# A two-layer decoder step: key weights split beside the first gelu, queries scaled by VectorE into padded rows, spreading product one page later

## What was changed

The split of the key weights moves on GpSimd from behind the zeroing of `qz` to right behind the first gelu's argument. It waits there for `lru_gated`, since the memory of `comb_hi` and `comb_lo` held the recurrence's input `xc`; ScalarE therefore writes one logarithm to `ge` in place of `xc`. VectorE writes the scaled queries into `qz` in two passes of 64 partitions each, and GpSimd's two copies fall away. The spreading product stands behind page 13's products in place of page 12's.

```diff
@@ gpsimd @@
             gelu_argument(0, va)
+            pool.wait_ge(attw_in.sem, attw_in.at(l, 32))
+            pool.sem_inc(waits_passed, 1)
+            pool.wait_ge(lru_gated.sem, lru_gated.at(l, 1))
+            pool.sem_inc(waits_passed, 1)
+            nc.gpsimd.tensor_copy(comb_hi[:, :, :, 32:288], wk_raw[:])
+            pool.drain()
+            nc.gpsimd.tensor_tensor(comb_lo[:, :, :, 32:288], wk_raw[:], f(comb_hi[:, :, :, 32:288]), ALU.subtract).then_inc(wk_ready.sem, 1)
...
             pool.wait_ge(uq_copied.sem, uq_copied.at(l, 6))
             pool.sem_inc(waits_passed, 1)
-            nc.gpsimd.memset(qz[:], 0.0)
-            pool.wait_ge(attw_in.sem, attw_in.at(l, 32))
-            pool.sem_inc(waits_passed, 1)
-            pool.wait_ge(lru_diff.sem, lru_diff.at(l, 1))
-            pool.sem_inc(waits_passed, 1)
-            nc.gpsimd.tensor_copy(comb_hi[:, :, :, 32:288], wk_raw[:])
-            pool.drain()
-            nc.gpsimd.tensor_tensor(comb_lo[:, :, :, 32:288], wk_raw[:], f(comb_hi[:, :, :, 32:288]), ALU.subtract).then_inc(wk_ready.sem, 1)
-            pool.wait_ge(qn_ready.sem, qn_ready.at(l, 1))
-            pool.sem_inc(waits_passed, 1)
-            pool.drain()
-            for r in range(2):
-                rows = slice(64 * r, 64 * r + 64)
-                last = nc.gpsimd.tensor_copy(qz[rows].rearrange("p (j r) t -> p r j t", r=2)[:, r], qn[rows])
-            pool.drain().then_inc(qz_ready.sem, 1)
-
+            nc.gpsimd.memset(qz[:], 0.0).then_inc(q_zeroed.sem, 1)
@@ tensor: sequence @@
-                if tail and p == 12:
+                if tail and p == 13:
                     seq_spread(l, b - 1, 1 - par)
@@ scalar @@
-            A(xc[:], mu[:], ACT.Ln, bias=ones[:, 0:1])
+            act.wait_ge(gelu.sem, gelu.at(l, 1))
+            A(ge[:], mu[:], ACT.Ln, bias=ones[:, 0:1])
@@ vector @@
-            V.tensor_tensor(mu[:], mu[:], xc[:], ALU.subtract).then_inc(lru_diff.sem, 1)
+            V.tensor_tensor(mu[:], mu[:], ge[:], ALU.subtract).then_inc(lru_diff.sem, 1)
...
-            V.scalar_tensor_tensor(qn[:], qn[:], sm(S_GQK), tmp8[:, 4:8, :], ALU.mult, ALU.mult).then_inc(qn_ready.sem, 1)
+            dve.wait_ge(q_zeroed.sem, q_zeroed.at(l, 1))
+            for r in range(2):
+                rows = slice(64 * r, 64 * r + 64)
+                last = V.scalar_tensor_tensor(qz[rows].rearrange("p (j r) t -> p r j t", r=2)[:, r], qn[rows], sm(S_GQK)[rows],
+                                              tmp8[rows, 4:8, :], ALU.mult, ALU.mult)
+            last.then_inc(qn_ready.sem, 1)
```

More of the change, by code:

```diff
@@ L287, in build_program @@
     qpe_ready = Signal("query_rotary_ready", 1)
-    qz_ready = Signal("query_heads_ready", 1)
+    q_zeroed = Signal("query_rows_zeroed", 1)
     qpz_ready = Signal("query_rotary_heads_ready", 1)
@@ L478, in layer @@
             sp.wait_ge(latnew_ready.sem, latnew_ready.at(l, 1))
-            sp.wait_ge(qz_ready.sem, qz_ready.at(l, 1))
+            sp.wait_ge(qn_ready.sem, qn_ready.at(l, 1))
             sp.wait_ge(sgu_y.sem, sgu_y.at(l, 1))
@@ L844, in spatial_and_attention_inputs @@
             pe.wait_ge(attw_in.sem, attw_in.at(l, 32))
-            pe.wait_ge(qz_ready.sem, qz_ready.at(l, 1))
+            pe.wait_ge(qn_ready.sem, qn_ready.at(l, 1))
             for k in range(2):
@@ L1427, in prompt_attention @@
                 if h == 1:
-                    act.wait_ge(qz_ready.sem, qz_ready.at(l, 1))
                     act.wait_ge(qpz_ready.sem, qpz_ready.at(l, 1))
```

## The computation

```python
q = (rms_norm(cq, lp['q_a_norm']) @ lp['w_uq']).reshape(bsz, t, MLA_HEADS, QK_HEAD)
q_nope = rms_norm(q[..., :QK_NOPE], lp['q_nope_norm'])
q_pe = rope(rms_norm(q[..., QK_NOPE:], lp['q_rope_norm']), pos)
# recurrence
log_a = -LRU_C * r * softplus(-lam)
a, mult = exp(log_a), sqrt(-expm1(2.0 * log_a))
b = mult * (i * xc)                      # h = a * h + b
# expand_kv: keys from the latent, normalised per head
kv = (latent @ w_ukv).reshape(..., MLA_HEADS, QK_NOPE + V_HEAD)
k_nope, v = rms_norm(kv[..., :QK_NOPE], k_nope_norm), kv[..., QK_NOPE:]
# attend
s = (q_nope . k_nope + q_pe . k_pe) * ATTN_SCALE
p = softmax(where(mask, s, NEG_INF))
o = p @ v
```

## Baseline

| | before |
|---|---|
| median of 3 runs | 1718.25 us (1716.09 to 1723.1) |
| the profiled execution's own time | 1716.89 us |
| its span | 1715.3 us |
| TensorE matmul busy | 1615.4 us (94%) |
| VectorE busy | 1041.4 us (61%) |
| ScalarE busy | 943.5 us (55%) |
| GpSimd busy | 455.6 us (27%) |
| VectorE, one pass with three operands over 128x1280 (L1792, at 109.22 us) | 1.49 us |
| VectorE, one copy of 128x32 (L1806, at 116.47 us) | 0.18 us |
| VectorE idle before L1627 at 87.08 us | 4.04 us |
| TensorE idle before L978, put down to issue | 8.7 us, 16 times |

### Profiler output for the unedited kernel

One profiled execution on the slowest core, in us unless ns is written; L12 is line 12 of the kernel. 1 busy time (PEld: TensorE's weight loads), 2 busy tenths in 40 slices (PEclk: granted clock), 3 DMA queues, 4 the chain that ended last, 5 costly groups with the idle time before them and its releaser, 6 DMA issues.

```text
span 1715.3 us, 34636 instructions
## 1 busy us (share of the span) xinstructions
PE 1615.4 (94%) x10896; PEld 1539.8 (90%) x10896; DVE 1041.4 (61%) x1555; ACT 943.5 (55%) x1654; POOL 455.6 (27%) x523
## 2 busy tenths in 40 slices
PE   7988999999999989999989789999999999899998
PEld 6865999999999989999978669899999999899998
DVE  5566677778644655554374667777875536555533
ACT  6685777777634444433366847777765343443331
POOL 1033356666620000000011422666666100000000
PEclk9999999999999999999999999999999999999999
DMA  6311354454454434444444113545445444344542
GB/s 229 119 64 50 103 183 146 153 152 136 139 151 135 149 112 147 148 154 151 135 148 131 39 59 118 182 151 154 143 128 168 134 135 155 104 148 149 155 148 104
DMA packets 113795, 232.02 MB, mean 135 GB/s; under 512 B 12801, under 2 KB 78402, under 8 KB 113410
## 3 DMA queue, kind: packets, MB, share of 16 engines
q1 hardware_dynamic: 111458, 222.94, 41.9%
q0 software_dynamic: 2208, 7.51, 1.3%
HBM read 227.93 MB, written 2.46 MB: 134 GB/s over the span
## 4 chain that ended last, share of the span: by engine, by line
PE 69%; DVE 10%; ACT 7%; issue 6%; DVEq 4%; ACTq 2%; POOLq 1%; DMA 1%; POOL 0%
PE PS L720 45%; PE PS L963 16%; ACT L1190 1%; ACT ksqp L1190 1%; PE PS L745 1%; DVE sraw L1905 1%; DVEq L1906 1%; PE PS L996 1%; PE PS L958 1%; PE PS L997 1%; DVEq L1713 1%; ACT lt_hi L1190 1%; DVE mx L1928 1%; DVEq L1621 1%; DVE kss L1964 1%
## 5 line engine op out<-in xcount | busy, mean ns | idle before, releaser
L1627 DVE TENSOR_TENSOR w_lo<-raw,w_hi 128x1024 fp32r<-128x1024 f32 x258 | 317.0, 1229 | 286.9 <-ACT w_hi L1190 274.6
L720 PE MATMUL PS<-h_hi,w_hi 128*128 128x320 f32 x1360 | 429.4, 316 | 31.0 <-DVE h_lo L1630 20.8
L720 PE MATMUL PS<-h_lo,w_hi 128*128 128x320 f32 x1360 | 424.4, 312 | 0.0
L720 PE MATMUL PS<-h_hi,w_lo 128*128 128x320 f32 x1360 | 424.2, 312 | 0.0
L1190 ACT ACTIVATE w_hi<-raw 128x1024 fp32r<-128x1024 f32 x258 | 272.0, 1055 | 160.4 <-PE PS L720 134.9
L720 PEld LDWEIGHTS PS<-h_hi,w_hi 128*128 128x128 f32 x1360 | 259.0, 190 | 39.1 <-issue 16.8
L720 PEld LDWEIGHTS PS<-h_lo,w_hi 128*128 128x128 f32 x1360 | 259.3, 191 | 0.5
L720 PEld LDWEIGHTS PS<-h_hi,w_lo 128*128 128x128 f32 x1360 | 259.0, 190 | 0.0
L963 PE MATMUL PS<-comb_hi,lt_hi 128*128 128x288 f32 x1024 | 239.9, 315 | 0.0
L1190 ACT ACTIVATE ksqp<-PS 128x512 f32<-128x512 f32 x256 | 152.6, 596 | 148.1 <-PE PS L963 146.6
L1964 DVE TENSOR_REDUCE kss<-ksqp 128x8 f32<-128x512 f32 x256 | 172.2, 679 | 93.2 <-ACT ksqp L1190 92.7
(11 more groups left out here) (294 smaller groups left out, 2665.7 us busy)
## 6 DMA issues: line engine op xcount, KB each, us to landing
raw<-in_stream SPq DMA_DIRECT2D x258, 512.0 KB, 3.5
tpage<-in_tcache SPq DMA_DIRECT2D x256, 192.0 KB, 2.4
rrow<-in_rcache SPq DMA_DIRECT2D x256, 128.0 KB, 2.6
x<-in_xT SPq DMA_DIRECT2D x2, 640.0 KB, 5.4
sbias<-in_sbias POOLq DMA_DIRECT2D x2, 640.0 KB, 5.7
out_yT<-x SPq DMA_DIRECT2D x1, 1280.0 KB, 4.5
const<-in_consts SPq DMA_DIRECT2D x1, 1088.0 KB
wgate<-in_wgate POOLq DMA_DIRECT2D x2, 512.0 KB, 3.8
```

What stands on the lines that cost most here:

```text
L720: done = mm(out, w[:, slot, c], a, start=first and n == 0 and m == 0, stop=last and n == len(pairs) - 1 and m == 2)
L1627: V.tensor_tensor(w_lo[:, s, :], raw[:, s, :], f(w_hi[:, s, :]), ALU.subtract).then_inc(lo_done.sem, 1)
```

## Forecast, written ahead of the run

The prediction took the kernel to be bound by TensorE (busy 94%), so only its waits count. From 1718.25 us it took 4.6 us for query preparation and 7.7 us for the spreading product: 1706.0 us, range 1699 to 1713.

## On the chip

The kernel needs nearly the same time, 0.47% less.

| | before | after |
|---|---|---|
| median | 1718.75 us (6 runs, 1716.09 to 1723.1) | 1711.32 us (6 runs, 1707.79 to 1712.55) |
| ratio after / before | | 0.9953, 95% interval 0.9938 to 0.9968 |
| the profiled execution's own time, its span | 1716.89 us, 1715.3 us | 1707.79 us, 1706.2 us |

The kernel became 7.4 us faster by the medians, 5.5 to 10.7 us by the interval of the ratio. The profiled execution of after is the fastest of its six, so the two spans lie 9.1 us apart.

What follows compares the result with a forecast made beforehand.

Steps and rivals of the forecast that it cites:

- the scaling: VectorE's scaling of the queries in each layer's query preparation: 3.31 us, against 1.49 us for an unhindered pass.
- the two 128x32 operations: VectorE, query preparation: 1.11 and 1.23 us, each ending with a GpSimd copy into the padded rows; together 2.34 to 0.36 us.
- two half-partition passes: The scaling of the queries after the change: 1.49 us each, since elements per partition stay the same; 3.31 to 2.98 us.
- the chain: VectorE's operations up to the rotary queries: 2.3 us shorter per layer, under the 3.7 us that TensorE waits.
- everything behind it: Value weights' load and key normalisation, hanging on the chain or on TensorE: gain counted whole, 4.6 us over two layers.
- the key weights' split at 82 us: GpSimd's split moved to about 82 us, where VectorE soon idles for 4 us; might hold up a weight split needed at 85 us.
- 0.55 us of about 0.9 us idle: TensorE before the spreading product, at each of 14 places: 0.55 us back by moving it one page later, 7.7 us.
- that slower course: Held-up weight split at 82 us, and next sequence's first page delayed 0.5 us; without any gain 1728 us; chance of slower 0.03.

Runs made afterwards that it cites:

- query preparation alone: Changed kernel with the spreading product put back behind page 12, key weights' split and direct scaling into the padded rows kept: 1715.04 us, ratio 0.9981 against the kernel before.

## Looking back

### Why the prediction was right, and what was wrong in it

The forecast was 1706 us (1699 to 1713) from 1718.25 us, a gain of 12.3 us; measured are 1711.3 us, a gain of 7.4 us (5.5 to 10.7 by the interval of the ratio). Direction and range held, but the ratio of 0.9953 lies just inside the class "within 0.5%", which had the chance 0.24, and not in "faster", which had 0.73. The main cause of the measured gain is the spreading product, the small matmul that spreads the maxima to all partitions, one page later, behind page 13: with it alone the kernel takes 1711.8 us, 5.8 us below before by its ratio, and the two page loops take 5.6 us less. The query preparation alone brings 3.3 us (1715.0 us), of which, by an estimate from all runs, some 2 us go with a higher granted clock, 0.987 for 0.984. The largest part of the shortfall that the runs show has one reason: GpSimd's queue releases page 4 of each sequence. When one piece of that queue, the 1.0 us of the next sequence's query split, is moved to later pages on top of the change, the kernel takes 1701.0 us.

Step by step:

- That the scaling takes 3.31 us for GpSimd's subtraction, and the two 128x32 operations over 1.1 us for its copies: right. With only the key split moved, the scaling takes 1.55 us, and the small operations still take 1.10 and 1.22 us and end within 0.1 us of the copies; with the copies gone too they take 0.23 and 0.22 us. The Trainium skill, page "SBUF — State Buffer", section "Who interferes with whom", states that a VectorE instruction with two inputs in SBUF contends with a GpSimd instruction that reads SBUF. This case's traces agree: the 128x32 operations, which read two tiles, ended with the copies.
- That the scaling becomes two half-partition passes of 1.49 us: right within 0.1 us. They take 3.11 us together, so the direct write saves the copies and gives most of it back.
- That the chain is 2.3 us shorter per layer: 2.0 us measured (10.98 to 8.98 us from the scaling's start to the rotary queries).
- That everything behind it hangs on the same chain, so that it counts whole, 4.6 us over two layers: right for the stretch up to TensorE's first product with the value weights, which with this part alone comes 2.2 and 2.3 us earlier. As a size of the end-to-end gain it was too large: 3.3 us (1.4 to 5.2) measured with this part alone. From that product to the first page the granted clock decides: the same products took 45.2 us at a mean clock of 0.85, 43.0 at 0.92 and 41.9 at 0.96. The forecast had no term for it.
- That the key weights' split at 82 us stands in VectorE's idle time: right. The weight split of that unit kept 1.22 us; GpSimd's cast took the delay (1.87 us for 1.48).
- That 0.55 us of about 0.9 us idle come back at each of 14 places, 7.7 us: here the forecast failed, by size. The local part was right: from page 12 to page 15 a sequence takes 6.46 us, down from 7.04, and 0.42 us more, which the forecast did not have, come free up to page 3. But the sum took it that the freed time stays. Page 3 takes 3.72 us in place of 3.02, the stretch from page 15 to the next sequence's page 4 grew from 11.16 to 11.44 us, and the loops gained 5.1 us in the changed kernel, not 7.7. That stretch is as long as GpSimd's work: it begins with the row split that ScalarE releases behind page 15's scores, and ends with the rotary part of pages 4 and 5, at 304.08 us, with TensorE 0.27 us behind. Before the change the same piece ended 0.26 us ahead of page 4, with TensorE busy until then, so no wait was shown. With the query split off this queue as well, page 3 takes 2.95 us, the stretch 10.68 us, and the loops 12.4 us less than before.
- That the later spreading product might delay the next sequence's first page by 0.5 us: it didn't; page 15 to the next page 0 fell from 2.45 to 1.95 us. The 1728 us of that slower course do not follow from its terms either: 0.5 us at 14 places would be 7 us, which gives 1725 us.

### What to carry to other kernels

A wait that is taken away gives its time only up to the next engine that is just in time. Before counting it once per iteration, look through the loop for places where another engine's result lands a few tenths of a microsecond ahead of its use without any wait shown: here GpSimd's rotary part, 0.26 us ahead of page 4. Such an engine needs its pieces ordered by when they are needed: a piece that is due a whole sequence later had stood ahead of one that was due at once, and moving it on top of the change brought 10.4 us, more than the change's 7.4 us. When an operation of VectorE takes far longer than its twin of the same shape, look at what GpSimd is doing when it ends.

### What the runs showed of the hardware

- Which of two operations with two inputs each, one on VectorE and one on GpSimd, pays for their meeting depends on who starts first, and it can turn over with a shift of half a microsecond. VectorE's `lt_lo` and GpSimd's `r_lo` (both 128x512) met at page 3 in both kernels. Before, GpSimd began first (305.27 against 305.56 us) and took 1.20 us, VectorE 1.46. After, VectorE began first (301.37 against 301.55 us) and took 0.77 us, GpSimd 1.64: 0.44 us more on the very queue that released page 4. The kernel before has 36 such meetings: in the 34 where GpSimd began first the medians are 1.16 us for VectorE and 1.20 for GpSimd, in the 2 where VectorE did 0.76 and 1.64 us. In the changed kernel VectorE began first 10 times.
- A pass of VectorE over 64 partitions costs as much as one over 128 with the same elements per partition: 3.11 us for two against 1.55 us for one (64x1280 and 128x1280).
- One stretch of about 260 matmuls took 62.5 or 66.0 us in the two layers of one execution, with mean granted clocks of 0.97 and 0.90, the mean of times at 2.4 and at 1.2 GHz. The time also differs where nothing was changed: in the kernel with only the spreading product moved, VectorE's scaling began at 107.6 us and not at 105.8, ahead of any changed instruction, and 12 executions of the kernel with the queries alone lie between 1711.07 and 1719.81 us. A part worth 3 us is small against that.
